# Last expert stage of a two-block transformer: two light expert passes moved forward, the wide one to sixth place, gathers and tables spread anew

**Profile.** The page is one execution under the profiler, slowest core; times in us unless marked ns, Lnnn a source line. Parts: engine busy times, 40 slices in busy tenths (PEclk is TensorE's granted clock), DMA queues, the critical chain, the costliest instruction groups (busy, mean ns, idle before and its releaser), DMA issues.

```text
span 1745.5 us, 26538 instructions
## 1 busy us (share of the span) xinstructions
PE 1340.0 (77%) x11633; PEld 738.9 (42%) x11633; DVE 436.2 (25%) x1008; ACT 223.3 (13%) x472; POOL 25.7 (1%) x46
## 2 busy tenths in 40 slices
PE   7999666665666579898767676666599888999984
PEld 4745332332323234554323333332246655566653
DVE  1674211013100023742101000000026465422112
ACT  2122000000000021520000000000022234100001
POOL 0000000000000000000000000000020000000000
PEclk9998888888978899987888888777899998999987
DMA  9998999999999999959999999999961325879996
GB/s 377 368 362 344 428 422 427 424 426 424 426 424 426 425 406 334 363 185 398 424 425 424 427 423 427 423 427 423 420 236 54 145 109 186 337 293 412 420 421 283
DMA packets 88624, 633.88 MB, mean 363 GB/s; under 512 B 8412, under 2 KB 8412, under 8 KB 43200
## 3 DMA queue, kind: packets, MB, share of 16 engines
q1 hardware_dynamic: 84848, 619.56, 86.8%
q0 software_dynamic: 3664, 12.64, 2.1%
HBM read 631.11 MB, written 1.96 MB: 363 GB/s over the span
## 4 chain that ended last, share of the span: by engine, by line
DMA 50%; PE 39%; DVE 8%; ACT 1%; issue 1%; SPq 0%; DVEq 0%
PE ps L2303 37%; DMA ring<-in_moe_w_up 30%; DMA ring<-in_moe_w_down 14%; DMA ring<-in_moe_w 3%; DVE work L3006 3%; PE ps L2306 2%; DMA ring<-in_attn_w_qkv 1%; DMA ring<-in_fc_w_in 1%; DMA ring<-in_ada_w 1%; ACT work L2674 1%; SPq L327 0%; DVE work L823 0%; DVE work L808 0%; DVE work L2060 0%; DVE xn L1999 0%
## 5 line engine op out<-in xcount | busy, mean ns | idle before, releaser
L2303 PE MATMUL ps<-ring,work 128*32 128x256 f32 (+3 forms) x7984 | 750.4, 455 | 340.5 <-DMA ring<-in_moe_w_gate 148.3
L2303 PEld LDWEIGHTS ps<-ring,work 128*32 128x32 f32 (+2 forms) x7984 | 349.0, 131 | 718.7 <-issue 283.5
L2674 ACT ACTIVATE work<-ps 128x256 f32<-128x256 f32 (+4 forms) x169 | 77.7, 464 | 1208.7 <-PE ps L2303 1007.7
L3113 DVE TENSOR_TENSOR work<-work,ps 128x256 f32<-128x256 f32 x32 | 13.5, 422 | 624.5 <-ACT work L2674 624.5
L2303 PE MATMUL ps<-work 32*128 32x256 f32 (+6 forms) x1218 | 151.3, 429 | 10.4 <-ACT work L2674 7.8
L2303 PEld LDWEIGHTS ps<-work 32*128 32x128 f32 (+4 forms) x1218 | 100.4, 204 | 67.4 <-issue 48.7
L2303 PE MATMUL ps<-ring,hT 128*128 128x512 f32 (+1 forms) x224 | 92.4, 571 | 4.3 <-DMA ring<-in_attn_w_qkv 3.1
L2303 PE MATMUL ps<-ring,condT 128*32 128x512 f32 x560 | 74.8, 650 | 2.9 <-DMA ring<-in_ada_w 2.8
L2306 PE MATMUL ps<-const,work 128*128 128x128 f32 (+1 forms) x369 | 60.1, 292 | 10.3 <-ACT work L2674 3.9
L2303 PE MATMUL ps<-hT,ring 128*128 128x256 f32 x288 | 64.0, 381 | 2.3 <-DVE hT L2887 1.7
L2303 PEld LDWEIGHTS ps<-ring,hT 128*128 128x128 f32 x224 | 42.7, 193 | 52.8 <-issue 50.1
(11 more groups left out here) (322 smaller groups left out, 656.8 us busy)
## 6 DMA issues: line engine op xcount, KB each, us to landing
ring<-in_moe_w_up SPq DMA_DIRECT2D x64, 2048.0 KB, 17.7
ring<-in_moe_w_down SPq DMA_DIRECT2D x128, 1024.0 KB, 15.9
ring<-in_moe_w_gate SPq DMA_DIRECT2D x63, 2048.0 KB, 16.9
ring<-in_moe_w SPq DMA_DIRECT2D x96, 1024.0 KB, 10.1
ring<-in_ada_w SPq DMA_DIRECT2D x70, 1024.0 KB, 10.9
ring<-in_w_in SPq DMA_DIRECT2D x10, 1024.0 KB, 17.4
ring<-in_fc_w_in SPq DMA_DIRECT2D x6, 1024.0 KB, 16.1
ring<-in_attn_w_qkv SPq DMA_DIRECT2D x6, 1024.0 KB, 20.3
```

The costliest lines, as they stand in the source:

```text
L2303: return pe.matmul(out, lhsT, rhs, start=start, stop=stop, skip_group_check=True)
L2674: return nc.scalar.activation(out, in_, f, **kw)
L3113: v.tensor_tensor(hid, act, ps[:, 5, 0:SEQ], ALU.mult).then_inc(S("hid_ready"), 1)
```

**Timings so far.**

| | before |
|---|---|
| time, median of 3 (range) | 1746.79 us (1745.2 to 1750.5) |
| the profiled execution's own time / its span | 1747.33 us / 1745.5 us |
| TensorE busy | 1340.0 us (77%) |
| VectorE busy | 436.2 us (25%) |
| ScalarE busy | 223.3 us (13%) |
| granted TensorE clock, mean | 0.885 |
| bytes moved, mean rate | 633.88 MB, 363 GB/s |
| weight pieces of the last stage | 96 transfers of 1024.0 KB |

**Task.**

```python
def moe(x, router_w, router_b, w1, w3, w2):          # x: 256 x 1024; w1, w3: 16 x 1024 x 512; w2: 16 x 512 x 1024
    scores = jax.nn.softmax(x @ router_w, axis=-1)
    sel = scores + router_b
    ...                                              # best group of 4 experts by its two best, then the best 2 in it
    w = jnp.take_along_axis(scores, eidx, axis=1)
    gates = jnp.sum(one_hot(eidx) * (w / w.sum())[..., None], axis=1)
    for e in range(N_EXPERTS):
        h = jax.nn.silu(x @ w1[e]) * (x @ w3[e])
        out = out + gates[:, e:e + 1] * (h @ w2[e])
    return out
```

**Patch.** The order of the passes is given by a table of ranks. Behind the two held passes come two light ones (the two emptiest experts), then a 64-column one, the wide one (pass 5), seven of 64 columns, and three light ones. The chunks hold passes 0 to 4, 5 to 7, 8 to 11 and 12 to 15. Pass 0 no longer gathers; passes 1 to 4, 5 to 7 and 8 to 11 do. VectorE reads the place of each expert from a constant table, makes the one-hot matrix and its weighted form at separate points of a pass, and adds the second half of the gate row after the first pass's hidden product. In the code of the passes `p >= LIGHT` becomes `WIDTH[p] == CAP` throughout; those lines are left out here.

```diff
@@ -41,12 +41,16 @@
 CAP = 2 * SEQ // E
 ROOM = 64
 HELD = 2
-WIDE = HELD
-LIGHT = 11
-WIDTH = [2 * ROOM if p == WIDE else CAP if p >= LIGHT else ROOM for p in range(E)]
-CHUNK_OF = [(0, 3), (3, 7), (7, 11), (11, 16)]
-PAIRS = {0: ((1, 0),), 1: ((1, 1),), 2: ((1, 2), (1, 3)),
-         **{3 + u: ((2, u),) for u in range(4)}, **{7 + u: ((3, u),) for u in range(4)}}
+RANK_OF = (12, 13, 1, 0, 2, 3, 4, 5, 6, 7, 8, 9, 10, 11)
+LIGHT = 9
+WIDTH = [ROOM] * HELD + [2 * ROOM if r == 0 else CAP if r >= LIGHT else ROOM for r in RANK_OF]
+WIDE = WIDTH.index(2 * ROOM)
+CHUNK_OF = [(0, 5), (5, 8), (8, 12), (12, 16)]
+PAIRS = {**{1 + u: ((1, u),) for u in range(4)}, 5: ((2, 0), (2, 1)), 6: ((2, 2),), 7: ((2, 3),),
+         **{8 + u: ((3, u),) for u in range(4)}}
+NUMBERED = {0: 1, 3: 2, 7: 3}
+WEIGHED = {0: 0, 1: 1, 6: 2, 9: 3}
+SLOT_AT = [SEQ * c + sum(WIDTH[lo:p]) for c, (lo, hi) in enumerate(CHUNK_OF) for p in range(lo, hi)]
 NH, NKV, HD = 16, 4, 64
 REP = NH // NKV
 NEG = -1.0e30
@@ -116,6 +120,8 @@
     c["ones"] = np.ones((P, P))
     c["deal"] = (p[:, None, None] == 4 * (p % 32)[None, None] + np.arange(4)[None, :, None]).reshape(P, -1) * 1.0
     c["earlier"] = (p[:, None] < p[None]) * 1.0
+    c["rank_of"] = np.tile(RANK_OF, (P, 1))
+    c["slot_at"] = np.tile(SLOT_AT[HELD:], (P, 1)) + 1
     c["inv_freq"] = np.tile(10000.0 ** (-np.arange(0, HD, 2) / HD), (P, 1))
     return {k: np.ascontiguousarray(v, np.float32) for k, v in c.items()}
...
@@ -1960,14 +1965,14 @@
             link(v.tensor_tensor(grid, among.unsqueeze(1).broadcast_to([P, DYN, DYN]),
                                  among.unsqueeze(2).broadcast_to([P, DYN, DYN]), ALU.is_gt))
             link(v.reduce_sum(order, grid, X))
-            link(v.tensor_tensor(perm, C("iota")[:, 0:DYN].unsqueeze(2).broadcast_to([P, DYN, DYN]),
+            link(v.tensor_tensor(perm, C("rank_of").unsqueeze(2).broadcast_to([P, DYN, DYN]),
                                  order.unsqueeze(1).broadcast_to([P, DYN, DYN]), ALU.is_equal))
             link(v.tensor_tensor(grid, perm, C("iota")[:, HELD:E].unsqueeze(1).broadcast_to([P, DYN, DYN]), ALU.mult))
             link(v.reduce_sum(expert_f, grid, X))
             then(dve, v.tensor_copy(expert_i, expert_f), "order_ready")
             v.tensor_copy(loads[:, 0:HELD], counts[:, 0:HELD])
             v.tensor_scalar(wide_at, order, 0.0, -float(ROOM), ALU.is_equal, ALU.mult)
-            link(v.tensor_scalar(light_at, order, float(LIGHT - HELD), float(ROOM - CAP), ALU.is_ge, ALU.mult))
+            link(v.tensor_scalar(light_at, order, float(LIGHT), float(ROOM - CAP), ALU.is_ge, ALU.mult))
             link(v.tensor_tensor(loads[:, HELD:E], counts[:, HELD:E], wide_at, ALU.add))
             link(v.tensor_tensor(loads[:, HELD:E], loads[:, HELD:E], light_at, ALU.add))
             link(v.reduce_max(most[:, 0:1], loads, X))
@@ -2064,37 +2069,42 @@
                         .broadcast_to([P, n, copies, w]),
                         gates_at[:, T, p0:p0 + n].unsqueeze(2).unsqueeze(3).broadcast_to([P, n, copies, w]), ALU.mult))
 
-            def build(c):
+            def numbered(c):
 
                 n = slots_in(c)
                 here_of(c)
                 onehot_part(v, link, c, 0, n, C("iota")[:, 0:n], here)
-                p0, p1 = CHUNK_OF[c]
+
+            def weighed_chunk(c):
+
                 if c >= 2:
                     dve.wait_ge(S("spread3_ps"), CHUNK_OF[c - 1][0])
-                weighed(c, 0, p0, p1 - p0, P // WIDTH[p0])
-
-            link(v.tensor_scalar(late, order, float(LIGHT - HELD), 0.0, ALU.subtract, ALU.max))
-            link(v.scalar_tensor_tensor(start, order, float(ROOM), wide_at, op0=ALU.mult, op1=ALU.add))
-            link(v.scalar_tensor_tensor(start, late, -float(ROOM - CAP), start, op0=ALU.mult, op1=ALU.add))
-            link(v.scalar_tensor_tensor(place[:, :, HELD:E], ranks[:, 0:2 * E]
-                                        .rearrange("p (t e) -> p t e", t=NT)[:, :, HELD:E], float(1 + SEQ - ROOM),
-                                        start.unsqueeze(1).broadcast_to([P, NT, DYN]), op0=ALU.add, op1=ALU.add))
+                p, end = CHUNK_OF[c]
+                while p < end:
+                    n = sum(WIDTH[q] == WIDTH[p] for q in range(p, end) if len(set(WIDTH[p:q + 1])) == 1)
+                    if p or c:
+                        weighed(c, slots_of(p).start, p, n, P // WIDTH[p])
+                    p += n
+
+            link(v.tensor_tensor(grid, order.unsqueeze(2).broadcast_to([P, DYN, DYN]),
+                                 C("rank_of").unsqueeze(1).broadcast_to([P, DYN, DYN]), ALU.is_equal))
+            link(v.tensor_tensor(grid, grid, C("slot_at").unsqueeze(1).broadcast_to([P, DYN, DYN]), ALU.mult))
+            link(v.reduce_sum(start, grid, X))
+            link(v.tensor_tensor(place[:, :, HELD:E], ranks[:, 0:2 * E]
+                                 .rearrange("p (t e) -> p t e", t=NT)[:, :, HELD:E],
+                                 start.unsqueeze(1).broadcast_to([P, NT, DYN]), ALU.add))
             link(v.tensor_tensor(place[:, :, HELD:E], place[:, :, HELD:E], mask[:, :, HELD:E], ALU.mult))
             for T in range(NT):
                 link(v.max(spots[:, T, :], place[:, T, :]))
             here_of(0)
             onehot_part(v, link, 0, 2 * ROOM, SEQ, C("iota")[:, 2 * ROOM:SEQ], here)
+            gates_in_order(dve, v, "routed_chain")
+            weighed(0, 0, 0, HELD, 2)
             dve.wait_ge(S("gate_bias"), 16 * 6)
             dve.wait_ge(S("gate_ps"), GATE_ROW[5])
             for h in range(2):
                 o = slice(ROOM * h, ROOM * h + ROOM)
                 link(v.tensor_tensor(gate_by_half[o, :], ps[o, h, :], gate[o, 512 * h:512 * h + 512], ALU.add))
-            then(dve, v.tensor_tensor(gate.rearrange("p (h f) -> p h f", h=2), ps[:, 0:2, :],
-                                      gate.rearrange("p (h f) -> p h f", h=2), ALU.add), "gate_ready")
-            gates_in_order(dve, v, "routed_chain")
-            weighed(0, 0, 0, HELD, 2)
-            weighed(0, HELD * ROOM, WIDE, 1, 1)
 
             def scaled_pairs(e):
@@ -2108,10 +2118,7 @@
 
             for e in range(E):
                 n = P_MOE_C + 6 * e
-                c = chunk_of(e)
-                if e == CHUNK_OF[c][0] and c + 1 < len(CHUNK_OF):
-                    build(c + 1)
-                hidden = 512 if e == WIDE else P if e >= LIGHT else SEQ
+                hidden = 512 if e == WIDE else P if WIDTH[e] == CAP else SEQ
                 dve.wait_ge(S("piece_used"), n + 4)
                 dve.wait_ge(S("act2_ready"), e + 1)
                 v.tensor_tensor(hid3[:, 0:hidden], act3[:, 0:hidden], ps[:, 5, 0:hidden], ALU.mult)\
@@ -2126,14 +2133,21 @@
                     .then_inc(S("spread3_ready"), 1)
                 if e != WIDE:
                     scaled_pairs(e)
+                if e == 0:
+                    then(dve, v.tensor_tensor(gate.rearrange("p (h f) -> p h f", h=2), ps[:, 0:2, :],
+                                              gate.rearrange("p (h f) -> p h f", h=2), ALU.add), "gate_ready")
+                if e in NUMBERED:
+                    numbered(NUMBERED[e])
                 dve.wait_ge(S("piece_used"), n + 6)
-                if e == LIGHT:
+                if e == WIDTH.index(CAP):
                     dve.wait_ge(S("quarters_ready"), 4)
                 out, src, by = ((ye3.rearrange("p (h f) -> p h f", h=2), ps[:, 6:8, :],
                                  gate.rearrange("p (h f) -> p h f", h=2)) if e == WIDE else
-                                (ye3[:, 0:SEQ], ps[:, 7, 0:SEQ], gate_by_quarter) if e >= LIGHT else
+                                (ye3[:, 0:SEQ], ps[:, 7, 0:SEQ], gate_by_quarter) if WIDTH[e] == CAP else
                                 (ye3[:, 0:512], ps[:, 7, :], gate_by_half))
                 v.tensor_tensor(out, src, by, ALU.mult).then_inc(S("ye3_ready"), 1)
+                if e in WEIGHED:
+                    weighed_chunk(WEIGHED[e])
         block = ctx.enter_context(nc.Block())
```

More of the change, by code:

```diff
@@ L536, in build @@
         start = moe2_area(DYN)
-        late = moe2_area(DYN)
         gates_at = moe2_area(NT, E)
@@ L1451, in scatter @@
                     for j in range(4):
-                        o, c0 = ((slice(0, P), SEQ * j) if p == WIDE else (slice(CAP * j, CAP * j + CAP), 0) if p >= LIGHT else
+                        o, c0 = ((slice(0, P), SEQ * j) if p == WIDE else (slice(CAP * j, CAP * j + CAP), 0) if WIDTH[p] == CAP else
                                  (slice(ROOM * (j // 2), ROOM * (j // 2) + ROOM), SEQ * (j % 2)))
@@ L1464, in gate_or_up @@
                     return mm(ps[:, bank, :], xk, w, first, end)
-                if p >= LIGHT:
+                if WIDTH[p] == CAP:
                     for j in range(4):
@@ L1479, in turned_hidden @@
                         last = tr(ps[:, 4, P * f:P * f + P], hid3[:, c0:SEQ * (f // 2) + SEQ:2])
-                elif p >= LIGHT:
+                elif WIDTH[p] == CAP:
```

(4 more changed lines are left out.)

**Predicted.** The prediction took the weight stream to bound the end: 12 us of gaps less 4 left, plus 2 from pass 0, about 10 us off, the tail unchanged. It forecast 1737 us, 1732 to 1744 in 8 of 10 cases.

**After the run.** Run time stayed within half a per cent, down by 0.48%.

| | before | after |
|---|---|---|
| time, median of 5 each (range) | 1746.14 us (1745.2 to 1750.5) | 1737.46 us (1736.11 to 1739.71) |
| the profiled execution's own time / its span | 1747.33 / 1745.5 us | 1737.96 / 1736.2 us |

The ratio is 0.9952, with a 95% interval of 0.994 to 0.9963: the change is 8.7 us faster by the medians. Repeated later beside 17 runs of the kernel before it took 1736.09 us against 1746.59 us, a ratio of 0.9936 (0.992 to 0.9952).

The account below looks back on a forecast made before the run.

Parts of the forecast that it names:

- The stream of weights sets the end: At the stage's end: the last piece is used at 1726.3 us; the end moves only by earlier gaps in the stream.
- The wide pass empties the stream unless TensorE has caught up: In the old order: about 11 us of gap, plus 1 to 2 us behind; 3 to 4 us left with light passes early.
- a light pass that was put too dear: In the early light passes: an estimated 11 us of TensorE a pass with its gather.
- a backlog that was undersized: As the wide pass begins: the stream is continuous from about 1516 us and has a backlog of four to five pieces.
- The sum, 12 less 4 plus 2: At the stream's end: 12 us of gaps, less 4 left, plus 2 from pass 0, about 10 us off.
- A shorter pass 0 passes on 2 us to the end: In pass 0: without its 1.36 us VectorE wait and 1.9 us gather, slots come free 2 to 3 us sooner.
- The way to the other side: In the early light passes: waits lower the clock, later passes starve the stream, ending near 1753 us; slower overall 0.05.

**Why the prediction was right, and which terms of it were not.**

**The main cause.** The change is 8.7 to 10.5 us faster (1746.14 to 1737.46 us, and 1746.59 to 1736.09 us when repeated) because two light passes now stand ahead of the wide one. The weights come in pieces through a ring of eight slots, and the next transfer starts when TensorE has used a piece. A light pass measured 9.0 us of TensorE where its six pieces take 14.9 us to arrive, so when the wide pass comes, pieces for nearly all slots have already been requested, and the stream of weights goes on while TensorE is slow: the worst stretch from the wide pass on has a DMA share of 0.90 instead of 0.52. The order of the passes alone, with the old front of the stage, took 1736.34 us. With one light pass ahead instead of two the kernel took 1740.43 us, and with none, though the wide pass stayed in sixth place, 1745.5 us. Light passes early but behind the wide one were not tried.

**The stream of weights sets the end: right.** The prediction said that the end moves only by the gaps in the transfers earlier in the stage. The gaps from 1499 to 1628 us, counted by the share of the DMA engines, fell from 13.7 to 5.2 us, by 8.5 us, and by the bytes moved against a full 422 GB/s from 19.7 to 10.2 us, by 9.5 us; the last piece that TensorE waits for is used 9.1 us earlier; the tail behind it is 19.0 us, as against 19.2. The prediction called that piece the last one used; two more follow it, which TensorE uses at 1730.91 us before and at 1721.60 us after, without waiting for them.

**The wide pass empties the stream unless TensorE has caught up: right, with a light pass that was put too dear and a backlog that was undersized.** The prediction put 11 us of gap plus 1 to 2 us behind it on the old order, and a full pass of weights at 14.9 us, which the 64-column passes merely match. The experiments bear that out: with the wide pass in sixth place and no light one early, the 64-column passes ahead of it followed each other every 14.9 us without a wait, and the share of the stream still fell to 0.55 in a 16 us window. The prediction estimated 11 us of TensorE for a light pass, from a group of 144 products that took 7.44 us. That group still held the last 16 products of a 64-column pass. The early light pass that can be measured by itself took 9.0 us: 9.67 us from the begin of the last products of pass 2 to that of pass 3's, less a wait of 0.65 us. So where the prediction expected a backlog of four to five pieces as the wide pass begins, TensorE came up with the stream entirely and waited 4.5 us for pieces in passes 3 and 4. The gap left from the wide pass on was expected at 3 to 4 us, with 1 to 2 us more in the 64-column passes; it measured 4.1 us for both (0.95, 0.90, 0.95 and 0.99 against 1.01). The sum, 12 less 4 plus 2, leaves these 1 to 2 us out, and puts at 12 us a gap that measured 13.7.

The pace of a 64-column pass can be checked on its rows: 16 products of 512 columns and 64 of 256 took 10.56 us in one group. The Trainium skill, "TensorE: Matmul & The Clock Gate", section "Wait — 56ns, not 53.3ns?", gives a warm matmul its columns at 2.4 GHz and about 2.5 ns more; by that page's figures the estimate is 10.4 us. The trace agrees.

**A shorter pass 0 passes on 2 us to the end: not borne out.** This is the step of the sum that failed. Pass 0 did become 3.0 us shorter up to its last group of products (11.6 instead of 14.6 us), but the gather that it lost went to another pass. With the new front and the old order the kernel took 1748.06 us, ratio 1.0008 (0.9998 to 1.0017), because the wide pass began as late as before, counted from pass 0. In the new order the kernels with the old and with the new front took 1736.34 and 1736.09 us. Time saved there can turn into waiting: TensorE idles 4.5 us for weights in the passes behind. That is argued from the trace. The intervals of these two kernels leave some 4 us either way, so 2 us from the front in the new order are neither shown nor excluded. That the sum still came out near the measured time is in part luck: the order alone gave 10 us, where the prediction gave it 8.

**The way to the other side did not come.** The prediction feared that TensorE's waits in the early light passes would lower its granted clock, as in the late ones, and that the time would be near 1753 us. In the changed kernel the clock stayed at 1.00, the 2.4 GHz level, in every window from 1484 to 1690 us, through waits of 0.45 to 1.50 us ahead of five groups that ran 1.12 or 1.95 us. It fell only in the light passes at the end, to 0.77 from 1690 to 1705 us, where TensorE was busy 10.5 of 15 us and waits for weights anyway.

The clock did fall early in the stage behind a longer wait: with the new order and the old front TensorE waited 2.95 us for VectorE in pass 0, and in the 4.2 us behind that the clock was 0.60 and eight products took 3.17 instead of 1.89 us. The Trainium skill, "TensorE: Matmul & The Clock Gate", section "What's actually happening", says that the clock follows how busy TensorE has been recently. The trace agrees in direction, as each fall came behind waits; it does not tell why short waits went with a lower clock at the end and not ahead of the wide pass.

**The later place of the wide pass: not a cause.** With the light passes early and the wide one directly behind them, in fifth place, the kernel took 1734.8 us, at least as fast as the change.

**What to carry to other kernels.**

Where one ordered ring of buffers feeds passes of unequal cost, the sum of the work alone does not tell the time: look at whether the consumer has caught up with the stream just ahead of its most expensive pass. Put cheap passes there, as many as the expensive one needs, rather than at the end, where the stream is the limit anyway and their slack is lost. Passes that cost the consumer as much as the stream neither build nor use up a backlog, and shortening a step inside a stretch that later waits for the stream need not show at the end.

**What the runs showed that was not expected.**

A wait of 2.95 us for VectorE in pass 0, in the kernel with the new order and the old front, was followed by a granted clock of 0.60 for 4.2 us, and the time was 1736.34 us even so.

The begin of pass 0 differs by up to 5.6 us between profiles of kernels whose code up to there does the same: 1480.52, 1480.91, 1484.08, 1484.30, 1484.37, 1484.86, 1485.23 and 1486.09 us. Times of the kernel before ranged from 1743.6 to 1751.6 us. What sets the begin stays open. So single profiles can't settle terms of 2 or 3 us here; the comparison of many runs, or stretches counted from a common point, can.
